# A weight stream laid out in device memory by DMA engine instead of by tile

### What does this kernel compute?

```python
xn = rms_norm(x, attn_norm)
proj = xn @ w_in                                 # 2048 -> 5152 columns, split among the heads
y_gla = gla_group(...)                           # gated linear attention, both directions
y_na  = natten_group(...)                        # 2-D neighbourhood attention
y_mem = memory_group(m_q, mem, mem_wkv, ...)     # cross-attention into 256 memory tokens
x = x + concat([y_gla, y_na, y_mem]) @ w_out
h = rms_norm(x, ffn_norm)
gate, up = split(h @ ffn_w13)                    # 2048 -> 2 * 5632
x = x + (silu(gate) * up) @ ffn_w2               # 5632 -> 2048
```

### What does the change do?

The host writes the stream in another order. Before, it is `[180, 128, 2048]`: tile after tile, each one megabyte of 128 rows. After, it is `[16, 1440, 2048]`: the first index is a sixteenth of the partitions (eight of them), the second is eight rows for each of the 180 tiles. So the 64 KB that a tile has for partitions 0 to 7 lie right behind the same partitions' 64 KB of the tile before it, and the sixteen parts begin 11.8 MB apart. The views that the transfers read, and the two that split the first and the last tile in halves, follow from that. The view `quarters` of `stage` has its middle dimensions exchanged, so that a half of `stage` is 8 KB in a row in each partition instead of four runs of 2 KB.

```diff
-        quarters = stage[:].rearrange("p (i t c) -> p i t c", i=4, t=NT)
+        quarters = stage[:].rearrange("p (t i c) -> p i t c", i=4, t=NT)
...
-                tile = wstream[n].rearrange("p (k c) -> p k c", c=CH)
+                tile = wstream[:, 8 * n:8 * n + 8]
                 if n == TILES - 1:
-                    sp.dma_start(raw[slot[n]][:, 0:2], tile[:, 0:2]).then_inc(last_first, 16)
-                    sp.dma_start(raw[slot[n]][:, 2:4], tile[:, 2:4]).then_inc(raw_landed[slot[n]], 16)
+                    sp.dma_start(raw[slot[n]][:, 0:2], tile[:, :, 0:2 * CH]).then_inc(last_first, 16)
+                    sp.dma_start(raw[slot[n]][:, 2:4], tile[:, :, 2 * CH:4 * CH]).then_inc(raw_landed[slot[n]], 16)
                 else:
                     sp.dma_start(raw[slot[n]], tile).then_inc(raw_landed[slot[n]], 16)
...
-            first = wstream[0].rearrange("p (k c) -> p k c", c=CH)
+            first = wstream[:, 0:8]
             sp.dma_start(mem_quarter[0][:, 0:512], memT[0, :, 0:512]).then_inc(memT_first, 16)
-            sp.dma_start(raw[0][:, 0:2], first[:, 0:2]).then_inc(raw_first, 16)
+            sp.dma_start(raw[0][:, 0:2], first[:, :, 0:2 * CH]).then_inc(raw_first, 16)
             sp.dma_start(mem_quarter[0][:, 512:1024], memT[0, :, 512:1024]).then_inc(memT_landed[0], 16)
-            sp.dma_start(raw[0][:, 2:4], first[:, 2:4]).then_inc(raw_landed[0], 16)
+            sp.dma_start(raw[0][:, 2:4], first[:, :, 2 * CH:4 * CH]).then_inc(raw_landed[0], 16)
...
-        return np.concatenate(parts), gate_w, np.ascontiguousarray(vec), order
+        by_engine = np.concatenate(parts).reshape(TILES, 16, 8, 4 * CH).transpose(1, 0, 2, 3)
+        return np.ascontiguousarray(by_engine).reshape(16, 8 * TILES, 4 * CH), gate_w, np.ascontiguousarray(vec), order
```

### Where does the old version spend its time?

How to read it: one execution, slowest core, us unless ns; L and a number is a source line. 1 busy time by engine, 2 the same in 40 slices (tenths; PEclk the granted TensorE clock), 3 DMA queues, 4 the chain that set the end, 5 groups by cost and what they waited for, 6 DMA issues and landing times.

```text
span 576.3 us, 5915 instructions; the slowest of 8 cores (571.9 to 576.3 us)
## 1 busy us (share of the span) xinstructions
PE 490.6 (85%) x2392; PEld 231.4 (40%) x2392; DVE 115.2 (20%) x197; ACT 130.2 (23%) x220; POOL 39.0 (7%) x51
## 2 busy tenths in 40 slices
PE   8899999998999999999997787668686666776765
PEld 4688676474555653343332222222121222222221
DVE  3679734517641021020000000000000000000000
ACT  4667433925433240022000000000000000000010
POOL 1022601210301001000000000000000000000000
PEclk9899999999999999999999899998989999999999
DMA  7999999996999999999999999999999999999994
GB/s 228 344 326 336 342 325 342 334 321 237 325 319 348 342 343 347 335 325 337 346 343 326 334 337 339 346 321 347 341 334 342 333 343 336 334 342 322 338 346 172
DMA packets 31464, 188.45 MB, mean 327 GB/s; under 512 B 3213, under 2 KB 3469, under 8 KB 10702
## 3 DMA queue, kind: packets, MB, share of 16 engines
q1 hardware_dynamic: 31280, 187.68, 96.8%
q10 hardware_dynamic: 158, 0.40, 0.3%
HBM read 187.80 MB, written 0.26 MB: 326 GB/s over the span
## 4 chain that ended last, share of the span: by engine, by line
DMA 49%; PE 47%; SPq 1%; DVE 1%; ACT 1%; issue 0%; DVEq 0%; ACTq 0%
DMA raw<-wstream 34%; PE ps L941 17%; PE ps L934 15%; DMA keys_gla<-wstream 11%; DMA A_late<-wstream 4%; PE ps L1006 3%; PE ps L1190 3%; PE ps L948 2%; PE ps L954 1%; PE ps L1113 1%; PE ps L968 1%; PE ps L1125 1%; PE ps L1089 1%; PE ps L1019 1%; DVE w_lo L724 1%; SPq L369 0%
## 5 line engine op out<-in xcount | busy, mean ns | idle before, releaser
L941 PE MATMUL ps<-raw,x1T_s 128*64 128x512 f32 x384 | 92.9, 604 | 31.1 <-DMA raw<-wstream 31.0
L746 DVE TENSOR_TENSOR hT_s<-ps,silu_g 128x256 f32<-128x256 f32 x11 | 4.7, 425 | 298.3 <-PE ps L948 298.3
L941 PEld LDWEIGHTS ps<-raw,x1T_s 128*64 128x64 f32 x384 | 23.6, 136 | 91.1 <-DMA raw<-wstream 61.1
L934 PE MATMUL ps<-w_hi,A_hi 128*128 128x512 f32 x128 | 53.3, 416 | 4.4 <-DVE w_lo L724 3.7
L724 DVE TENSOR_TENSOR w_lo<-raw,w_hi 128x1024 fp32r<-128x1024 f32 x38 | 49.8, 1315 | 33.9 <-ACT w_hi L498 33.8
L934 PE MATMUL ps<-w_lo,A_hi 128*128 128x512 f32 x128 | 50.7, 396 | 0.0
L934 PE MATMUL ps<-w_hi,A_lo 128*128 128x512 f32 x128 | 50.6, 395 | 0.0
L498 ACT ACTIVATE w_hi<-raw 128x1024 fp32r<-128x1024 f32 x38 | 39.9, 1060 | 23.6 <-PE ps L934 16.5
L941 PE MATMUL ps<-raw,own_x 128*64 128x512 f32 x160 | 39.5, 606 | 0.0
L701 ACT ACTIVATE gate_f<-ps,stat 128x512 f32<-128x512 f32 x11 | 7.6, 687 | 116.3 <-PE ps L941 116.3
L934 PEld LDWEIGHTS ps<-w_hi,A_hi 128*128 128x128 f32 x128 | 24.3, 190 | 17.2 <-DVE w_lo L724 6.5
(11 more groups left out here) (201 smaller groups left out, 516.1 us busy)
## 6 DMA issues: line engine op xcount, KB each, us to landing
raw<-wstream SPq DMA_DIRECT2D x112, 1024.0 KB, 28.2
w_late<-wstream SPq DMA_DIRECT2D x18, 1024.0 KB, 20.2
A_late<-wstream SPq DMA_DIRECT2D x12, 1024.0 KB, 23.1
stage<-wstream SPq DMA_DIRECT2D x10, 1024.0 KB, 32.9
keys_gla<-wstream SPq DMA_DIRECT2D x7, 1024.0 KB, 32.2
k_e<-wstream SPq DMA_DIRECT2D x7, 1024.0 KB, 32.3
memory<-wstream SPq DMA_DIRECT2D x6, 1024.0 KB, 32.6
stage<-memT SPq DMA_DIRECT2D x3, 512.0 KB, 12.5
```

The lines of the kernel that those rows point to most:

```text
L934: mm = pe.matmul(ps[:, BANK[c] + t, :], tokens(2 * q + k, part, t), w[:, s, k, :], start=q == 0 and k == 0 and n == 0, stop=q == 7 and k = ...
L941: mm = pe.matmul(ps[k * TQ:(k + 1) * TQ, bank, :], stationary(k), raw[slot[u // 2]][:, 2 * (u % 2) + k, :], start=first, stop=last)
```

### How long did it take before?

| | before |
|---|---|
| median of 3 runs | 577.47 us |
| the profiled execution | 578.17 us |
| its span, slowest core (2) | 576.3 us |
| spans of all cores | 571.9 to 576.3 us |
| TensorE busy | 490.6 us (85%) |
| VectorE, ScalarE, GpSimd busy | 115.2, 130.2, 39.0 us |
| moved by DMA | 188.45 MB in 31464 packets |
| mean rate | 327 GB/s |
| chain that ended last | DMA 49%, PE 47% |

### What was expected?

Transfers were taken to bound the kernel: 188.45 MB at about 337 GB/s is 559 us, plus some 17 us for head and tail. From 577 us, less 1 or 2 us, it predicted 576 us, range 560 to 590.

### Faster or slower?

Slower: a run takes 28.4% more time than it did.

The changed kernel is slower by more than a quarter: the time over the kernel before is 1.2835, 95% interval 1.268 to 1.2991. The profiled execution took 737.1 us against 578.17 us. The executions of this kernel scatter from 737.1 to 804.4 us with a median of 794.0, and its cores within one execution from 633.6 to 735.3 us, where those of before lay within 5 us of each other. Because of that scatter a ratio is taken from undisturbed executions alone (here the fastest two, 737.1 and 744.6 us) and named only where there are such; elsewhere the fastest execution and the median stand.

The account below looks back on a forecast made before the run.

Parts of the forecast that it names:

- What bounds the kernel: Whole kernel: transfers bound it nearly everywhere, so time is bytes over rate, 188.45 MB at about 337 GB/s.
- the 17 us above 559: Head and tail of the span: their slower rate adds some 17 us to 559 us, giving 576 us.
- The memory gives nearly the same rate: Weight stream: sixteen reads 11.8 MB apart, in 8 KB runs, keep nearly the same rate; one per cent is worth 5.6 us.
- the strongest case on the other side: Weight stages: sixteen distant streams per core collide in memory, rate falls 4%, about 600 us; chance of slower 0.16.
- The gain from longer runs: Ten tiles landing in stage: runs of 8 KB instead of 2 KB, some 3,840 packets fewer, gain 0 to 2 us.
- The premise of the change: Every tile transfer: each engine still gets 64 KB of the 1,024 KB tile, for eight partitions.

### Why was the prediction wrong?

**What bounds the kernel: right.** The prediction said that the time is the bytes over the rate, and that one per cent of rate is worth 5.6 us. The rate fell from 327 to 256 GB/s, and 188.45 MB at 256 GB/s is 736 us, the span after. One reading in it was loose: the 17 us above 559 were put down to the head and the tail, but about 5 of them come from the stretch between 30 and 147 us, where the rate was 322 GB/s and less in place of 337. The forecast does not hang on that.

**"The memory gives nearly the same rate": this step failed.** It rested on the size of the packets (8 KB before and after) and looked at one side of the transfer only, where its bytes lie in device memory. The size did stay, but 8 KB packets at the shortest duration of 309 ns fell from 66% to 0.8% of all. The range of 560 to 590 us followed from that step, and so did the strongest case on the other side, which named the right quantity with the wrong mechanism and size: streams that collide in the memory, 4% of rate, 600 us.

**The main cause of the measured outcome: the shape of the new source, 16 pieces of eight rows, over a destination of 128 partitions. It is not the layout in memory.** With the same far-apart stream cut into 32 pieces of four rows, the kernel took 582.2 us, 0.9947 of the kernel before on the same chip, in place of 1.2835 times. With each partition's rows in one stretch, the regions for eight partitions just as far apart as in the change, and the transfer again written as 128 rows, it took 581.0 us, 0.9912 times. With the data of a tile back within one or two megabytes, but the source still in 16 pieces of eight, it stayed slow: 724.2 us at the fastest with a gap of 8 KB between pieces, 710.3 us in unbroken blocks of two tiles (1.2108 times). Three other pitches of the change were all above 707 us.

**How that shape costs time.** The loss depends on how a tile is cut into pieces, not on where its data lie. Splitting each tile of the kernel before into partitions 0 to 63 and 64 to 127, in the old two-level form with 8 KB packets, brought the same picture (717.6 us at the fastest; in the profiled execution of 775.9 us, 234 to 237 GB/s on the slowest core and 0.9% of 8 KB packets at 309 ns), while as many transfers over all 128 partitions, in packets of 4 KB, took 599.2 us. That split left every address as it was. No run changed the order of writing without that of reading, so that the destination is the place is argued, not shown.

The reading that fits all nine runs is that engines meet at the write ports of SBUF. The packets' durations fit two sharing one port: in the changed kernel 38.6% of the 8 KB packets took 500 to 640 ns, up to about twice 309, and only 1.4% more than that, where before those were 7.7% and 8.4%; that they share a port is not seen. The Trainium skill, "DMA: Bandwidth & Descriptors", section "The descriptor swizzle", states that in a 128-partition transfer engine 0 writes partitions 0 to 3 and 32 to 35, engine 1 writes 4 to 7 and 36 to 39, and so on, so that each engine has a port to itself. The Trainium skill, "SBUF — State Buffer", section "Door 1: The DMA port swizzle", puts exactly those eight partitions on one port, and says that 64 neighbouring partitions reach only half of the ports. If a source of 16 outermost pieces gives one piece to each engine, which no run here shows, engine 0 has the partitions 0 to 7, which by that map lie on two ports that engine 4, with 32 to 39, uses as well, while pieces of four rows can be dealt out as before. The 582.2 us with pieces of four and the 717.6 us and more with 64 partitions agree with that. Both shapes can also run fast for a time, which the fastest core of the 64-partition run shows with 348 GB/s: engines that share ports need not be at the same one at once. The packet records do not name their engine, so which engine wrote which partition is inferred, not seen.

**The gain from longer runs: small, and hidden by the loss.** The prediction put the gain of stage's tiles in 8 KB runs at 0 to 2 us. The two runs that had those runs of 8 KB and a far-apart stream without the costly shape were faster than the kernel before by 0.9% (0.6 to 1.1) and 0.5% (0.3 to 0.7), 3 to 5 us of 585, so a little more than was forecast. Whether the longer runs or the distant layout brings that was not separated. The premise of the change, that an engine serves eight neighbouring partitions anyway, is doubtful too: on the reading above it does so only once the source is cut in sixteen.

### What carries over to other kernels?

Give the source of a transfer into 128 partitions an outermost level of 128 rows at one pitch, or of 32 pieces of four (334 to 337 GB/s here in the long stages), not of 16 pieces of eight (269 to 277 on the slowest core), and do not fetch 64 partitions at a time (234 to 237). Read the shape of both sides after a change of layout; a reshape on the host that looks free can add a level to every transfer. When the rate falls while the DMA engines stay fully busy, look at the durations of packets of one size. Here the shortest duration all but disappeared, and few packets took more than twice it. Such a picture suggests a shared place on the way, and the destination has to be asked as well as the source.

### What did the runs show of the hardware that was not expected?

- Distance cost nothing: sixteen regions 11.8 MB apart, read in rows of 8 KB at a pitch of 1.47 MB, moved at 334 to 336 GB/s, those of the kernel before at 337.
- The 16 by 8 source cost 22% of the mean rate (256 for 327 GB/s) and made the cores of one execution differ by 102 us, where before they lay within 5 us.
- The costly shapes are not slow all the time. In the changed kernel core 3 moved 224 GB/s between 30 and 100 us, 291 between 300 and 400, and 343 between 500 and 600, more than the 337 of the kernel before. With the tiles in blocks of two the slowest core moved 231 GB/s for a while and then, from about two thirds of its span on, mostly 329 and more with the same transfers, as this row of its page (GB/s in 40 slices) shows. A meeting of engines that can fall out of step would do that, and it would explain why executions and cores scatter; no run here isolates it.

```profile
GB/s 184 244 234 228 261 260 259 268 252 243 241 238 236 231 231 229 231 231 234 234 235 239 241 244 259 264 279 328 360 341 301 339 344 329 295 334 330 339 335 134
```
